# Making the low halves of 18 projection weight tiles on VectorE instead of GpSimd

## The diff under test

GpSimd no longer makes the low halves of tiles 8 to 27; VectorE makes them at fixed places of its own program: tile 8 right behind tile 7, tile 9 behind the copy of the beta columns, tile 10 behind the arithmetic on lambda, and each further tile at the head of the attention step ahead of the one that uses it. (GpSimd then waits for the scores alone before it writes zeros.)

```diff
@@ GpSimd
-            pool.wait_ge(s_lo, T_KQ)
-            lows(T_KQ, T_OUT)
             pool.wait_ge(s_sc, H * NB)
             g.memset(zeros[:], 0.0).then_inc(s_zm, 1)
@@ VectorE
             weight_low(T_KQ - 1)
+            weight_low(T_KQ)
             dve.wait_ge(s_bas, 1)
             tt(baw_lo[:], baw[:], baw_hi[:].bitcast(F32), ALU.subtract).then_inc(s_bas, 1)
             for m in range(16, 24):
                 mod_tile(m)
             gate_columns(0)
...
             v.tensor_copy(baT[:], bank[2][0:8, :]).then_inc(s_bac, 1)
+            weight_low(T_KQ + 1)
             for m in range(24, EARLY):
                 mod_tile(m)
             dve.wait_ge(s_lame, 1)
             tt(lam[:, 2:3], lam[:, 0:1], lam[:, 1:2], ALU.subtract)
             v.drain()
             ts(lam[:, 2:3], lam[:, 2:3], LAMBDA_INIT, -1.0, ALU.add, ALU.mult)
+            weight_low(SLOT0)
             dve.wait_ge(s_ba, 1)
...
             v.drain()
             for s in range(T_OUT - SLOT0):
+                if SLOT0 + s + 1 < T_OUT:
+                    weight_low(SLOT0 + s + 1)
                 if 3 <= s <= H * NB + 1:
                     attn_out(s - 3)
                 if s < H * NB:
                     biased(s)
```

## The computation

```python
def hybrid_mixer(h, w_in, ...):
    proj = h @ w_in                      # float32
    qa, ka = proj[..., 0:A], proj[..., A:2 * A]
    ...
    lam = (jnp.exp(jnp.sum(lambda_q1 * lambda_k1))
           - jnp.exp(jnp.sum(lambda_q2 * lambda_k2)) + lambda_init)
    oa = diff_attention(qa, ka, va, lam)
    ...
    qkv = jax.nn.silu(causal_depthwise_conv(proj[..., 3 * A:3 * A + 3 * G], conv_w))
    ...
```

## The kernel as it stood

| what | value |
|---|---|
| time, median of 3 | 1724.1 us |
| time of the profiled execution | 1715.41 us |
| its span | 1713.6 us |
| TensorE busy | 1677.3 us (98%) |
| VectorE busy | 1207.9 us (70%) |
| GpSimd busy | 923.7 us (54%) |
| chain that ended last, share of TensorE | 92% |
| low halves by GpSimd (whole kernel) | 38, mean 2517 ns |
| low halves by VectorE (whole kernel) | 247, mean 1222 ns |

### Its profile

The page is one execution under the profiler, slowest core; times in us unless marked ns, Lnnn a source line. Parts: engine busy times, 40 slices in busy tenths (PEclk is TensorE's granted clock), DMA queues, the critical chain, the costliest instruction groups (busy, mean ns, idle before and its releaser), DMA issues.

```text
span 1713.6 us, 25758 instructions
## 1 busy us (share of the span) xinstructions
PE 1677.3 (98%) x8004; PEld 1395.8 (81%) x8004; DVE 1207.9 (70%) x2989; ACT 695.0 (41%) x1044; POOL 923.7 (54%) x715
## 2 busy tenths in 40 slices
PE   6999999989999999999999999999999999999998
PEld 5777898878888888888888888888888888888886
DVE  7876677344687898777877742223888889888886
ACT  5454564553342344444333444323333333333333
POOL 0233302223355776667667776664676767767740
PEclk9999999999999999999999999999999999999999
DMA  9842294223236444444444444448999999999994
GB/s 358 308 149 74 78 417 182 88 85 123 85 115 225 155 159 145 141 144 144 145 147 148 147 145 140 139 147 306 346 351 378 347 374 363 374 381 338 381 356 153
DMA packets 149364, 376.21 MB, mean 220 GB/s; under 512 B 32049, under 2 KB 64945, under 8 KB 146097
## 3 DMA queue, kind: packets, MB, share of 16 engines
q1 hardware_dynamic: 114480, 308.04, 50.3%
q0 software_dynamic: 34816, 67.41, 11.0%
HBM read 312.25 MB, written 63.11 MB: 219 GB/s over the span
## 4 chain that ended last, share of the span: by engine, by line
PE 92%; DVE 4%; DMA 1%; ACT 1%; issue 1%; SPq 1%; DVEq 0%; ACTq 0%
PE bank L1141 17%; PE bank L1142 17%; PE bank L1143 17%; PE bank L1576 10%; PE bank L1578 10%; PE bank L1580 10%; PE bank L1362 1%; PE bank L1349 1%; PE bank L1536 1%; DMA g_in<-gate_scratch 1%; DVE modr L1648 1%; PE bank L1208 1%; PE bank L1232 1%; PE bank L1489 0%; PE bank L1491 0%
## 5 line engine op out<-in xcount | busy, mean ns | idle before, releaser
L673 POOL DMA_INDIRECT gate_scratch<-merged,idx_cell x384 | 438.1, 1141 | 207.4 <-issue 112.5
L1141 PE MATMUL bank<-act_hi,whi 128*128 128x512 f32 x1312 | 514.7, 392 | 1.6 <-POOL wlo L612 1.2
L1142 PE MATMUL bank<-act_lo,whi 128*128 128x512 f32 x1312 | 511.5, 390 | 0.1
L1143 PE MATMUL bank<-act_hi,wlo 128*128 128x512 f32 x1312 | 511.2, 390 | 0.1
L2053 DVE TENSOR_TENSOR wlo<-raw,whi 128x1024 fp32r<-128x1024 f32 x247 | 301.8, 1222 | 226.6 <-ACT whi L1049 171.2
L1576 PE MATMUL bank<-whi,chi 128*128 128x512 f32 x768 | 298.8, 389 | 0.8 <-DVE clo L2230 0.8
L1578 PE MATMUL bank<-wlo,chi 128*128 128x512 f32 x768 | 298.8, 389 | 0.0
L1580 PE MATMUL bank<-whi,clo 128*128 128x512 f32 x768 | 298.8, 389 | 0.0
L1141 PEld LDWEIGHTS bank<-act_hi,whi 128*128 128x128 f32 x1312 | 246.8, 188 | 53.0 <-POOL wlo L612 1.3
L1143 PEld LDWEIGHTS bank<-act_hi,wlo 128*128 128x128 f32 x1312 | 246.7, 188 | 51.5
L1142 PEld LDWEIGHTS bank<-act_lo,whi 128*128 128x128 f32 x1312 | 246.8, 188 | 50.6 <-issue 0.5
(11 more groups left out here) (363 smaller groups left out, 1827.9 us busy)
## 6 DMA issues: line engine op xcount, KB each, us to landing
raw<-in_expert_tiles SPq DMA_DIRECT2D x256, 512.0 KB
act_scratch<-aout SPq DMA_DIRECT2D x128, 256.0 KB
gate_scratch<-zeros SPq DMA_DIRECT2D x24, 1024.0 KB, 21.3
a_in<-act_scratch SPq DMA_DIRECT2D x128, 192.0 KB
g_in<-gate_scratch SPq DMA_DIRECT2D x128, 192.0 KB
modr<-in_mod_tiles SPq DMA_DIRECT2D x28, 512.0 KB
raw<-in_in_tiles SPq DMA_DIRECT2D x28, 512.0 KB
raw<-in_query_tiles SPq DMA_DIRECT2D x16, 512.0 KB
```

The costliest lines, as they stand in the source:

```text
L673: g.indirect_dma_start(out=gate_cells, out_offset=bass.IndirectOffsetOnAxis(ap=idx_cell[:, b, k:k + 1], axis=0), in_=merged[:, b, k:k + 1] ...
L1141: mm(out_bank[:], whi[:, slot, w], act_hi[:, k, :], start=(k == 0), stop=False)
L1142: mm(out_bank[:], whi[:, slot, w], act_lo[:, k, :], start=False, stop=False)
L1143: last = mm(out_bank[:], wlo[:, slot, w], act_hi[:, k, :], start=False, stop=(k == KD - 1))
```

## On the chip

The kernel needs nearly the same time, 0.33% more.

The changed kernel takes 1725.87 us (median of 22 runs, 1721.69 to 1734.74) against 1720.38 us (22 runs, 1715.51 to 1727.07) for the kernel before: ratio 1.0033, 95% interval 1.0022 to 1.0044. It is slower, by 5.5 us between the medians (5.7 us by the ratio, 0.0033 x 1720.4).

A forecast was written before the change was run, and what follows sets the result against it. TensorE was taken to bound the stretch (92% of the last-ending chain). Tile 10 3.2 us late less 0.2 us of waiting gave plus 3.0 us, a possible clock drop left outside the sum; forecast 1727.5 us, range 1722.5 to 1731.5.

The forecast's parts named there:

- Tile 10 starts 3.2 us later, at about 90.0 us: TensorE's tile 10: its low half follows VectorE's lambda arithmetic, which waits for ScalarE's exponential; start moves from 86.83 us.
- VectorE's earlier work ends near 87.2 us and adds nothing: VectorE before tile 10: low halves 8 and 9 and unstretched modulation tiles finish near 87.2 us, without adding delay.
- The steady attention steps neither gain nor lose: Attention steps: 1.15 us more VectorE time per tile mostly fits its 1.4 us wait; otherwise ready about 1 us early.
- The net of 3.0 us: Whole kernel: tile 10's 3.2 us delay less some 0.2 us gives plus 3.0 us, passed on by TensorE's chain.
- a wait of 0.2 us: Waiting for the first difference: some 0.2 us of it goes, a gain set against the late tile 10.
- a clock that may fall behind the idle and cost 1 to 2.5 us: TensorE after its 4.4 us idle ahead of tile 10: clock may drop, adding 1 to 2.5 us.
- the 0.76 that it leaned on: Clock granted to TensorE in the window at 372 us, after a similar gap, cited for the possible clock drop.
- its chance of over 0.3% slower: Whole kernel: 0.22 for slower by over 0.3%, beside 0.73 within 0.3% and 0.05 faster by over 0.3%.
- The strongest way to a faster kernel: Relieved steps and a missed clock dip near 184 us outweigh late tile 10, ending at 1721 us; no separate chance.

## Afterwards

### Why the prediction was right in its mechanism and short in its size

**Main cause.** The low half of weight tile 10 was placed behind VectorE's arithmetic on lambda, which waits for an exponential that ScalarE takes only after tile 9. TensorE therefore waits 4.42 us for tile 10 instead of 1.20 and starts it 3.22 us later. With that one low half moved, and everything else as before the change, the kernel took 1.0030 (1.0011 to 1.0048) times the time before, against 1.0033 for the whole change; with the low halves of tiles 10 and 11 put ahead of that arithmetic, the changed kernel took 0.9998 (0.9980 to 1.0016).

**Tile 10 starts 3.2 us later, at about 90.0 us.** Right: 3.22 us later, at 90.29 us in a trace in which the small transposes ahead of it come 0.24 us later. The reason given, a low half queued behind a wait that it has no part in, is the one that the two opposite experiments confirm.

**VectorE's earlier work ends near 87.2 us and adds nothing.** Right: the last modulation tile ended near 87.4, and VectorE then sat idle 1.26 us before the exponential came.

**The steady attention steps neither gain nor lose.** Nearly. The first ones gained back 0.32 us, of which the prediction had counted 0.2, and two later ones lost 0.33 and 0.24 us. What the sum missed is the copy of the attention values, which now stands behind a low half of 1.22 us and lets the next values wait; only differences and low halves had been considered.

**The net of 3.0 us is the step that failed, in size: the clock was left out of the likeliest case.** A late start of 3.2 us less a wait of 0.2 us gave plus 3.0 us, where 5.5 us were measured. (The forecast itself lies 3.4 us above its starting point; no step is named for the other 0.4 us.) The prediction told of a clock that may fall behind the idle and cost 1 to 2.5 us, but had no term for it in the sum, and its chance of over 0.3% slower was only 0.22; the ratio came to 1.0033 (1.0022 to 1.0044). The 1 to 2.5 us was a guess: the 0.76 that it leaned on is the mean of a window that lies mostly inside an idle stretch of 6.03 us, and says nothing of a price. In the profiled execution the clock was granted 0.57 in the 4 us behind the wait, and the fall cost 1.56 us, which lies between the two. Over all runs the mean granted clock was 0.9915 with the change (22 runs) and 0.9930 before (46 runs, those that went with the experiments). As time lost, (1 - clock) x span, that is an estimate of 14.7 us against 12.0, so 2.7 us more. The lists of runs give about the same split, where runs at one granted clock are put side by side:

| granted clock | before, median span (runs) | after, median span (runs) | difference |
|---|---|---|---|
| 0.994 | 1717.1 us (9) | 1720.3 us (3) | 3.2 us |
| 0.993 | 1718.9 us (7) | 1722.8 us (3) | 3.9 us |
| 0.992 | 1720.5 us (2) | 1722.0 us (5) | 1.5 us |
| 0.991 | 1722.9 us (10) | 1725.3 us (5) | 2.4 us |
| 0.990 | 1721.1 us (5) | 1726.2 us (4) | 5.1 us |

At one and the same clock the change costs 1.5 to 5.1 us, with few runs to a row, and 3.2 us in the middle one, which fits the late start; the rest of the 5.5 us goes with the lower clock. Why the clock is lower on the mean is not settled. That it is the fall behind the wait alone is not shown: with 18 matmuls put into the wait to keep TensorE busy the clock there stayed at 1.00, and the kernel still took 1.0042 (1.0025 to 1.0058) times the time before, an interval too wide to rule out that the fall was gained back. The profiled execution with the change also had a lower clock near 185 us (0.83 against 0.91 in 180 to 200 us) and near 225 us (0.83 against 1.00 in 220 to 230 us), where the order of TensorE's work is unchanged.

**The absolute time** (1727.5 us forecast, 1725.87 measured) came out closer than the change did, by luck: the forecast started from 1724.1 us, the median of the three runs given, and the kernel before had a median of 1720.38 over 22 runs.

**The strongest way to a faster kernel,** relieved steps and a fall of the clock near 184 us that the shifted work would miss, did not come: the steps gave 0.32 us, and that fall was there, and longer.

**The relief of VectorE and GpSimd was real and worth almost nothing.** Modulation tiles of 3.35 us went down to 1.22 us, but in the attention steps TensorE was not waiting for them. At tile 10 it had been waiting, for a low half that took GpSimd 5.71 us beside such tiles, and there the late place took back more than the relief gave: made early on VectorE instead, between two modulation tiles, that low half took 1.21 us, and TensorE did not wait for it.

### What to carry to other kernels

When work moves to another engine, its cost is mostly not its length but what now stands ahead of it in that engine's program: look for a wait in front of it that it has no part in, and follow that wait to its end. Here one piece of 1.2 us behind such a wait delayed TensorE by 3.2 us, and the pieces in the later steps together by about 0.6 us. And mending the first late piece can uncover the next one behind the same wait or the one after it, so look at the two or three that follow.

### What the runs showed of the hardware that had not been expected

The clock of TensorE falls in different stretches in executions of one and the same kernel, and with it the time: 46 runs of the kernel before had mean granted clocks of 0.990 to 0.996 and spans of 1712.6 to 1724.1 us. In all six profiled executions the clock also falls around a stretch of 32 matmuls with one column each, between the scores of step 12 and those of step 13, though TensorE is busy all through it (20.00 of 20 us from 180 us on in the kernel before). Before the change this stretch took 3.71 us from 178.49 us, and the start of the next tile ran at 1.2 GHz (0.53 granted over 182.7 to 186.0 us); with the change it took 5.21 us from 183.83 us, and the clock fell inside it (0.69 over 183.8 to 189.0 us). A second stretch of this kind, 3.63 us from 211.51 us in the kernel before, was followed by no fall there. What decides is not shown. So from an experiment that keeps the clock up in one place, a gain in the whole time need not show.
